# Mixture of experts in blocks of 32 tokens on four column groups, first and second layers of neighbouring experts alternated

## Chip, cores, metric

The kernel runs on one core of a Trainium2 chip. The metric is the device time of the whole program in microseconds; lower is better. The time before is 4253.74 us, the median of three runs (4252.82 to 4256.19).

## What is computed

A block of a transformer with a mixture of experts, followed by two layers of another block. The change is in the mixture of experts: 512 tokens of 1024 values, each sent to 4 of 32 experts, so 2048 rows in all. Cut to what matters:

```
logits = h @ w_router + b_router
top_val, top_idx = lax.top_k(logits, TOP_K)
gates = softmax(top_val)
# assignments are sorted by expert and cut into blocks of one expert each; for a block (tok_b, e):
xb = h[tok_b]
u = xb @ w1[e] + b1[e]                      # 1024 -> 2048
glu = minimum(u[:, 0::2], 7.0)
lin = clip(u[:, 1::2], -7.0, 7.0)
act = glu * sigmoid(1.702 * glu) * (lin + 1.0)
y = act @ w2[e] + b2[e]                     # 1024 -> 1024
out[token] += gate * y
```

All of it is float32. The weights of one expert are 12 MB, those of all 384 MB, and each is read once.

## The kernel before

Stages follow each other with a barrier between them. The front (modulation, projections, recurrence) ends before 1060 us; `router` makes for each expert the number of its blocks (`nblki`), for each block the list of its tokens (`list`), and for each token and choice the row of its result (`slot`). `experts` computes the blocks, `combine` gathers the results by `slot`, adds them with their gates and normalizes. Then come two layers of the second block, which the change does not touch.

In `experts` a block has 64 rows of one expert. Each engine runs a loop over the 32 experts and in it a loop over the expert's blocks, whose number is read from memory; blocks are counted through in a register, and semaphores order the engines.

SyncE streams the weights: `raw` is a ring of 16 slots of 1 MB (`RING`), an expert has 12 pieces (`piece_source`: four with the first half of the first layer, four with its second half, four with the second layer). A slot is loaded anew when the last block of its expert has used it (`used`, L1308).

POOL gathers the rows of the next block from `expert_in` in HBM (`xrow`, 64 rows of 4 KB, L1327), after it has computed their index (L1333), and makes `pick` (L1336), the selection of the expert's bias.

TensorE takes a block in one go: bias (L1369), first layer (L1382), transposes of the activations `arow` (L1388), second layer (L1382 too), transposes of the next block's rows (L1356, L1358). The tokens are the stationary operand, 128 inputs by 64 tokens; the array is used as two column groups, each of which gives 64 partitions of the result with another half of the 1024 columns:

```
for h in range(2):
    part = slice(HT * h, HT * h + HT)
    ...
    mm = pe.matmul(o, x, M["raw"][:, slot, k, h * 512:(h + 1) * 512], ...)
```

The profile shows each such float32 matmul as two instructions. VectorE reads the result and clamps it (L1473, L1474), combines (L1477, L1480), ScalarE has the sigmoid (L1441, with a table load), copies the transposed activations (`aT`, L1447), the transposed rows (`xT`, L1430) and the result (`yrow`, L1456), and issues two writes of the result to `expert_out` (L1426). There is one buffer of each. A block waits until the writes of the one before have landed, before `yrow` is filled again.

`expert_out` is cleared in the front (L478), in four writes of 4 MB.

## Time and profile before

| | |
|---|---|
| median of 3 runs | 4253.74 us (4252.82 to 4256.19) |
| the profiled execution, its time | 4251.69 us |
| its span, first to last instruction | 4249.7 us |
| mean granted TensorE clock | 0.874 |
| TensorE matmul busy | 3319.1 us, 78% of the span |
| TensorE weight load busy | 2128.4 us |
| VectorE, ScalarE, POOL busy | 1567.0, 1008.2, 109.2 us |
| moved by DMA | 636.98 MB, mean 150 GB/s |

A clock of 1.0 is 2.4 GHz, 0.5 is 1.2 GHz. Busy TensorE includes the time in which a matmul is on its way through the array, so it isn't work at the array's peak. PE stands for TensorE, PEld for its weight loads, DVE for VectorE, ACT for ScalarE; ACTq and SPq are the DMA queues of ScalarE and SyncE.

### The profile page before, as it was taken

To read this page: it belongs to the slowest core of one execution; us is meant where nothing else is said; L and a number is where in the kernel's file an instruction comes from. 1 tells how busy PE (TensorE), PEld (TensorE's weight loads), DVE (VectorE), ACT (ScalarE), POOL (GpSimd) and SP (SyncE) were. 2 spreads that over 40 slices of the span, in tenths; PEclk is the share of its full clock that TensorE was granted. 3 is DMA by queue.
4 is the path that set the end of the run, shared out by engine and by line. 5 is a ranking of instruction groups with operands and counts; after the bars stand their busy time and mean duration, and the time that the engine had idled before them with its cause. 6 is when DMAs were issued, how large, how long until landed. Compare 5 with 4: busy or idle time off the path is not lost. (4 is left out here: it accounts for less than half of the span.)

```text
span 4249.7 us, 64075 instructions
## 1 busy us (share of the span) xinstructions
PE 3319.1 (78%) x25287; PEld 2128.4 (50%) x25288; DVE 1567.0 (37%) x2526; ACT 1008.2 (24%) x1766; POOL 109.2 (3%) x207
## 2 busy tenths in 40 slices
PE   4897576474289988999999537977699569878797
PEld 1776476463233222333333126865487458665585
DVE  5536656653211110111111345443533236336332
ACT  1332212211011111111111022342522223325321
POOL 0000000000000000000000100000000000000000
PEclk8998687687599999999999768996999789969898
DMA  9520000002559899998969713320031133200321
GB/s 338 187 108 2 2 3 3 2 3 82 226 184 347 329 398 401 399 381 302 364 218 384 283 63 102 88 41 1 21 109 50 63 109 96 53 13 1 99 80 60
DMA packets 248120, 636.98 MB, mean 150 GB/s; under 512 B 29940, under 2 KB 69620, under 8 KB 246868
## 3 DMA queue, kind: packets, MB, share of 16 engines
q1 hardware_dynamic: 230626, 586.83, 38.6%
q10 hardware_dynamic: 11044, 25.67, 1.7%
q0 software_dynamic: 6224, 21.24, 1.6%
q8 instruction: 169, 2.77, 0.3%
q14 instruction: 57, 0.47, 0.0%
HBM read 593.58 MB, written 40.11 MB: 149 GB/s over the span
## 5 line engine op out<-in xcount | busy, mean ns | idle before, releaser
L1382 PE MATMUL ps<-raw,ex_xT 128*64 128x512 f32 x3072 | 704.4, 603 | 32.5 <-DMA raw<-in_w_dram 32.4
L1382 PEld LDWEIGHTS ps<-raw,ex_xT 128*64 128x64 f32 x3072 | 206.0, 137 | 437.2 <-issue 367.6
L1473 DVE TENSOR_SCALAR ex_gl<-ps 128x256 f32<-128x256 f32 x96 | 40.8, 425 | 1038.8 <-PE ps L1382 1038.8
L1382 PE MATMUL ps<-raw,ex_aT 128*64 128x512 f32 x1536 | 353.2, 597 | 13.7 <-DMA raw<-in_w_dram 12.6
L1382 PEld LDWEIGHTS ps<-raw,ex_aT 128*64 128x64 f32 x1536 | 104.1, 136 | 217.4 <-issue 185.0
L1701 PE MATMUL ps<-zhi,hh_z 128*128 128x512 f32 (+1 forms) x448 | 170.2, 380 | 28.3 <-DVE zlo L1809 28.3
L2262 PE MATMUL ps<-uhi,u_hh 128*128 128x512 f32 x384 | 151.4, 394 | 49.5 <-DVE ulo L2308 49.5
L2308 DVE TENSOR_TENSOR ulo<-oT,uhi 128x2048 fp32r<-128x2048 f32 x36 | 82.5, 2293 | 256.3 <-ACT uhi L2285 256.3
L1703 PE MATMUL ps<-zhi,hl_z 128*128 128x512 f32 (+1 forms) x448 | 169.7, 379 | 0.0
L1702 PE MATMUL ps<-zlo,hh_z 128*128 128x512 f32 (+1 forms) x448 | 169.6, 379 | 0.0
L2264 PE MATMUL ps<-uhi,u_hl 128*128 128x512 f32 x384 | 150.8, 393 | 0.0
L2263 PE MATMUL ps<-ulo,u_hh 128*128 128x512 f32 x384 | 150.8, 393 | 0.0
L2285 ACT ACTIVATE uhi<-oT 128x2048 fp32r<-128x2048 f32 x36 | 69.0, 1916 | 292.2 <-PE ps L2264 271.1
L1447 ACT ACTIVATE ex_aT<-ps 128x256 f32<-128x256 f32 x96 | 36.9, 384 | 420.2 <-PE ps L1388 420.2
L1813 DVE TENSOR_TENSOR zlo<-oT,zhi 128x1024 fp32r<-128x1024 f32 (+1 forms) x64 | 74.6, 1166 | 132.6 <-ACT zhi L1738 132.0
L1738 ACT ACTIVATE zhi<-oT 128x1024 fp32r<-128x1024 f32 (+1 forms) x64 | 64.9, 1013 | 210.1 <-PE ps L1703 152.8
L1441 ACT ACTIVATE ex_arow<-ex_gl 128x256 f32<-128x256 f32 x96 | 40.0, 416 | 313.5 <-DVE ex_gl L1473 313.5
L176 PE MATMUL ps<-small,mem 128*128 128x128 f32 x32 | 7.3, 421 | 135.7 <-PEq L154 135.7
L1701 PEld LDWEIGHTS ps<-zhi,hh_z 128*128 128x128 f32 x448 | 85.1, 190 | 44.4 <-DVE zlo L1809 29.1
L2262 PEld LDWEIGHTS ps<-uhi,u_hh 128*128 128x128 f32 x384 | 73.1, 190 | 65.5 <-DVE ulo L2308 50.3
L2112 ACT ACTIVATE za<-ps,nsa_nm 128x256 f32<-128x256 f32 (+3 forms) x160 | 81.3, 513 | 100.9 <-DVE nsa_nm L2136 100.9
L2075 PE MATMUL ps<-small,za 128*128 128x128 f32 x544 | 83.9, 285 | 17.1 <-DVE za L2147 17.1
(560 smaller groups left out, 6421.5 us busy)
## 6 DMA issues: line engine op xcount, KB each, us to landing
raw<-in_w_dram SPq DMA_DIRECT2D x384, 1024.0 KB, 18.2
oT<-in_w_in_dram SPq DMA_DIRECT2D x64, 512.0 KB, 3.6
mT<-in_w_ada_dram SPq DMA_DIRECT2D x12, 2048.0 KB, 17.3
oT<-in_w_in_dram SPq DMA_DIRECT2D x24, 1024.0 KB, 5.3
expert_out<-xn SPq DMA_DIRECT2D x4, 4096.0 KB, 16.2
expert_out<-ex_yrow ACTq DMA_DIRECT2D x98, 128.0 KB, 6.3
modb<-in_w_in_dram SPq DMA_DIRECT2D x10, 1024.0 KB, 6.6
oT<-in_w_mem_kv_dram SPq DMA_DIRECT2D x8, 1024.0 KB, 6.8
```

The costliest lines, as they stand in the source:

```text
L1382: mm = pe.matmul(o, x, M["raw"][:, slot, k, h * 512:(h + 1) * 512], start=(s >= 8 and kk == 0), stop=(kk == 7))
L1701: pe.matmul(o, x_hi, w_hi, start=(kk == 0), stop=False)
L1702: pe.matmul(o, x_hi, w_lo, start=False, stop=False)
L1703: last = pe.matmul(o, x_lo, w_hi, start=False, stop=(kk == KD - 1))
L1813: dve.tensor_tensor(lo[q % nh][cut], raw[q % nr][cut], hi[q % nh][cut].bitcast(F32), ALU.subtract).then_inc(lo_done, 1)
L2075: mm = pe.transpose(ps[:, 4 + x, b * P:(b + 1) * P], Z["p"][:, i % NB, x, b * P:(b + 1) * P], S("ident"))
L2112: act.activation(Z["p"][:, i % NB, x, 0:u["n"]], ps[:, (i % 2) * 2 + x, 0:u["n"]], ACT.Exp, bias=Z["nm"][:, i % 4, x:x + 1], accum_out=Z[" ...
L2262: pe.matmul(o, xh[:, kk, at], hi[q % nh][:, k, :], start=(part != 1 and k == 0), stop=False)
L2263: pe.matmul(o, xh[:, kk, at], lo[q % nh][:, k, :], start=False, stop=False)
L2264: mm = pe.matmul(o, xl[:, kk, at], hi[q % nh][:, k, :], start=False, stop=(kk == last_k))
L2285: act.activation(hi[q % nh][:, :, :], raw[q % nr][:, :, :], ACT.Copy).then_inc(hi_done, 1)
L2308: dve.tensor_tensor(lo[q % nh][:, :, :], raw[q % nr][:, :, :], hi[q % nh][:, :, :].bitcast(F32), ALU.subtract).then_inc(lo_done, 1)
```

## The change

A block has 32 rows (`BT`), so `expert_out` has 96 blocks of 32 rows at most (`MAXB`), and the clearing is three writes. The array is used as four column groups: the same 128 x 32 of tokens is loaded for each, and each has another quarter of the 1024 columns, 256 in a matmul of the first layer. In the second layer the 256 are taken in two halves of 128, with a bank for each. The bias is two matmuls of 256 columns, high and low part, for each half of the first layer.

The loop over the blocks of an expert is cut in two: `hidden(e)` does the first layer and leaves the activations in `arow`, which has 32 places; `result(e)` does the second layer. Every engine runs `hidden(0)`, `hidden(1)`, `result(0)`, `hidden(2)`, `result(1)` and so on, and the order in which the pieces are loaded into the ring follows that.

The rows come as 128 pieces of 1 KB (quarter j of the token's row on partitions 32 j to 32 j + 31). POOL gathers them into `land` and copies them to one of four places of `xrow`; VectorE copies that to `xin`, and two transposes make all of `xT`. The activations go through `ain` in the same way (ScalarE copies, two transposes). `yrow` has eight places, and POOL issues the writes of the results, four for a block, waiting before them for the writes of the block before. VectorE makes `pick`, once for each expert. The buffers lie in `x`, which is free in this stage.

Lines of the diff, in the order of SyncE, POOL, TensorE, ScalarE, VectorE, buffers:

```diff
-MAXB = 64
+BT = 32
+MAXB = SEQ * TOPK // BT + E
...
-                if nb + 2 <= n < nb + 6:
+                if nb + 2 <= n < nb + 2 + BT * MAXB // 1024:
...
-                last = pe.matmul(ps[0:64, 3, 0:MAXB], R["who"][:, j, :], R["where"][:, j, :], start=(j == 0), stop=(j == JK - 1))
+                for part in range(4):
+                    last = pe.matmul(ps[BT * part:BT * part + BT, 3, 0:MAXB + 4], R["who"][:, j, :], R["where"][:, j, :],
+                                     start=(j == 0), stop=(j == JK - 1))
...
+def first_pieces(A):
+    return [piece_source(A, q // 8, q % 8) for q in range(RING)]
...
+    NS, HEAD, NP, EU = RING, 8, 12, 4
+    HELD, YS, XS = 32, 8, 4
+    WIDE, OUT, ROWS, ACTS = (0, 1), (2, 3), 4, 5
...
+            def load(slot, e, s):
+                sp.dma_start(M["raw"][:, slot, :, :], piece_source(A, e, s)).then_inc(raw_in[slot], 16)
+            def reload(g, j):
+                through1.add(blocks_of(sp, g + 1))
+                through2.add(blocks_of(sp, g))
+                w1, w2 = through1.now(MAXB), through2.now(MAXB)
+                for r in range(NP):
+                    slot = (HEAD + NP * j + r) % NS
+                    if r < 8:
+                        sp.wait_ge(used1, w1 * 8 + r + 1)
+                    else:
+                        sp.wait_ge(used2, w2 * 4 + r - 8 + 1)
+                    if r < 4:
+                        load(slot, g + 2, r + 4)
+                    elif r < 8:
+                        load(slot, g + 1, r + 4)
+                    elif j < 5:
+                        load(slot, g + 3, r - 8)
+                    else:
+                        load(slot, g + 2, r)
...
+            w = through1.now(MAXB)
+            for s in range(8):
+                sp.wait_ge(used1, w * 8 + s + 1)
+                if s < 4:
+                    load(s, 0, 8 + s)
+                else:
+                    load(s, 2, s - 4)
+            with sp.Fori(0, 7) as i:
                 for j in range(EU):
...
+                    reload(i * EU + j, j)
+            reload(28, 4)
+            reload(29, 5)
...
+            pool.sem_inc(freed, YS - 1)
+            b1, b2, b3 = Blocks(pool, "pool_blocks1"), Blocks(pool, "pool_blocks2"), Blocks(pool, "pool_asked", 4)
+            xs, ys = Slots(pool, "pool_x", XS), Slots(pool, "pool_y", YS)
+            def gather(w, count):
+                pool.tensor_tensor(M["index"][:, :], R["list"][:, bass.ds(w, 1)], M["none"][:, :], ALU.add).then_inc(indexed, 1)
                 pool.wait_ge(stored, 16)
...
+                pool.wait_ge(indexed, count)
+                pool.indirect_dma_start(M["land"][:, :], None, rows_in.rearrange("t (j c) -> (t j) c", j=4),
+                                        bass.IndirectOffsetOnAxis(ap=M["index"][:, :], axis=0)).then_inc(gathered, 16)
+            def keep(w):
+                pool.wait_ge(gathered, w * 16 + 16)
+                pool.tensor_copy(M["xrow"][:, bass.ds(xs.now(), 1), :], M["land"][:, :].unsqueeze(1)).then_inc(ready, 1)
+                pool.wait_ge(ready, w + 1)
+                xs.step()
+            def rows_ahead(e):
                 with pool.Fori(0, blocks_of(pool, e)) as _:
...
+                    w = b1.now()
                     pool.wait_ge(turned, w + 1)
...
+                    keep(w + 2)
+                    gather(w + 3, b3.now(MAXB + 3))
+                    b3.add(1)
+                    b1.add(1)
+            def write(w, slot):
+                for j in range(4):
+                    y = M["yrow"][BT * j:BT * j + BT, bass.ds(slot, 1), :].rearrange("p a c -> p (a c)")
+                    pool.dma_start(rows_out[bass.ds(w * BT, BT), j * 256:(j + 1) * 256], y).then_inc(written, 16)
+            def results(e):
+                with pool.Fori(0, blocks_of(pool, e)) as _:
+                    w = b2.now()
+                    pool.wait_ge(y_out, w * 2 + 4)
+                    pool.wait_ge(written, w * 64 + 64)
+                    pool.sem_inc(freed, 1)
+                    write(w, ys.now())
+                    ys.step()
+                    b2.add(1)
+            pool.wait_ge(stored, 16)
+            write(0, YS - 1)
+            gather(0, 1)
+            keep(0)
+            gather(1, 2)
+            keep(1)
+            gather(2, 3)
+            rows_ahead(0)
+            with pool.Fori(0, E - 1) as e:
+                rows_ahead(e + 1)
+                results(e)
+            results(E - 1)
+            w = b2.now(MAXB)
+            pool.wait_ge(written, w * 64 + 64)
+            pool.wait_ge(gathered, w * 16 + 48)
...
+            def turn_act(w):
+                pe.wait_ge(loaded, w + 1)
+                for p in range(2):
+                    mm = pe.transpose(ps[:, ACTS, p * P:(p + 1) * P], M["ain"][:, p * P:(p + 1) * P], eye)
+                mm.then_inc(at, 1)
+            def hidden(e, parity, at_piece, landed):
+                pe.wait_ge(picked, e + 1)
                 with pe.Fori(0, blocks_of(pe, e)) as _:
...
+                    w = b1.now()
+                    for p in range(2):
+                        pe.wait_ge(read, w * 2 + p + 1)
+                        for half in range(2):
+                            pe.matmul(ps[:, WIDE[p], 0:256], M["pick"][:, parity, :], M["b12"][:, half, p, :], start=(half == 0), stop=False)
+                        for s in range(4 * p, 4 * p + 4):
+                            if s in (0, 2):
+                                pe.wait_ge(x_out, w * 2 + s // 2 + 1)
+                            slot = (at_piece + s) % NS
+                            pe.wait_ge(raw_in[slot], landed + 16 * ((at_piece + s) // NS + 1))
+                            for k in range(2):
+                                kk = 2 * (s % 4) + k
+                                for j in range(4):
+                                    mm = pe.matmul(ps[BT * j:BT * j + BT, WIDE[p], 0:256], M["xT"][:, kk % 2, kk // 2, :],
+                                                   M["raw"][:, slot, k, j * 256:(j + 1) * 256], start=False, stop=(kk == 7))
+                            mm.then_inc(used1, 1)
+                            if s == 6:
+                                turn_rows(w + 1)
+                    b1.add(1)
+            def result(e, at_piece, landed):
+                with pe.Fori(0, blocks_of(pe, e)) as _:
+                    w = b2.now()
+                    for h in range(2):
+                        pe.wait_ge(y_out, w * 2 + h + 1)
+                        for s in range(4):
+                            if h == 0 and s in (0, 2):
+                                pe.wait_ge(at_out, w * 2 + s // 2 + 1)
+                            slot = (at_piece + s) % NS
+                            if h == 0:
+                                pe.wait_ge(raw_in[slot], landed + 16 * ((at_piece + s) // NS + 1))
+                            for k in range(2):
+                                kk = 2 * s + k
+                                for j in range(4):
+                                    mm = pe.matmul(ps[BT * j:BT * j + BT, OUT[h], 0:P], M["aT"][:, kk, :],
+                                                   M["raw"][:, slot, k, j * 256 + h * P:j * 256 + (h + 1) * P], start=(kk == 0), stop=(kk == 7))
+                            if h == 1:
+                                mm.then_inc(used2, 1)
+                        if h == 0:
+                            mm.then_inc(y_prod, 1)
+                            turn_act(w + 1)
+                    b2.add(1)
             turn_rows(0)
...
+            hidden(0, 0, 0, 0)
+            hidden(1, 1, HEAD, 0)
+            turn_act(0)
+            result(0, HEAD + 8, 0)
+            def pair(g, j, landed):
+                hidden(g + 1, (j + 1) % 2, HEAD + NP * j, landed)
+                result(g, HEAD + NP * j + 8, landed)
...
+            with pe.Fori(1, 7) as i:
                 for j in range(EU):
...
+                    pair(i * EU + j, j, i * (16 * EU * NP // NS))
+            for j in range(3):
+                pair(7 * EU + j, j, 7 * (16 * EU * NP // NS))
+            result(E - 1, HEAD + NP * 3, 7 * (16 * EU * NP // NS))
...
+            def act_loaded(v):
+                act.wait_ge(acted, v * 2 + 2)
+                act.wait_ge(at, v)
+                act.activation(M["ain"][:, :], M["arow"][:, bass.ds(held.now(), 1), :].rearrange("p a c -> p (a c)"), ACT.Copy).then_inc(loaded, 1)
+                held.step()
+            def rows_turned(v, half):
+                act.wait_ge(turned, v + 3)
+                act.wait_ge(used1, v * 8 + 6 + 2 * half)
+                j = slice(2 * half, 2 * half + 2)
+                act.activation(M["xT"][:, :, j, :], ps[:, ROWS, 0:256].rearrange("p (i j t) -> p i j t", i=2, j=4)[:, :, j, :],
+                               ACT.Copy).then_inc(x_out, 1)
+            def act_turned(v, half):
+                act.wait_ge(at, v + 1)
+                act.wait_ge(used2, v * 4 + 2 + 2 * half)
+                act.activation(M["aT"][:, 4 * half:4 * half + 4, :], ps[:, ACTS, half * P:(half + 1) * P].rearrange("p (k t) -> p k t", k=4),
+                               ACT.Copy).then_inc(at_out, 1)
+            def hidden(e):
                 with act.Fori(0, blocks_of(act, e)) as _:
...
+                    w = b1.now()
                     def sigmoid(p):
...
+                        act.wait_ge(capped, w * 2 + p + 1)
...
+                    rows_turned(w + 1, 0)
+                    rows_turned(w + 1, 1)
                     sigmoid(1)
...
+                    b1.add(1)
+            def result(e):
+                with act.Fori(0, blocks_of(act, e)) as _:
+                    w = b2.now()
+                    act_loaded(w + 1)
+                    act.wait_ge(y_prod, w + 1)
+                    act.wait_ge(freed, w + 1)
+                    act.activation(M["yrow"][:, bass.ds(ys.now(), 1), 0:P].rearrange("p a c -> p (a c)"), ps[:, OUT[0], 0:P], ACT.Copy).then_inc(y_out, 1)
+                    act_turned(w + 1, 0)
+                    act_turned(w + 1, 1)
+                    act.wait_ge(used2, w * 4 + 8)
+                    act.activation(M["yrow"][:, bass.ds(ys.now(), 1), P:2 * P].rearrange("p a c -> p (a c)"), ps[:, OUT[1], 0:P], ACT.Copy).then_inc(y_out, 1)
+                    ys.step()
+                    b2.add(1)
...
+            result(0)
+            with act.Fori(1, E - 1) as e:
+                hidden(e + 1)
+                result(e)
+            result(E - 1)
...
+            def line(v):
+                dve.wait_ge(ready, v + 1)
+                dve.wait_ge(turned, v + 2)
+                dve.tensor_copy(M["xin"][:, :], M["xrow"][:, bass.ds(xs.now(), 1), :].rearrange("p a c -> p (a c)")).then_inc(lined, 1)
+                xs.step()
+            def hidden(e, parity):
+                dve.tensor_tensor(M["pick"][:, parity, :], S("eye32")[:, bass.ds(e, 1)].to_broadcast([P, P]), S("quarters"), ALU.mult).then_inc(picked, 1)
                 with dve.Fori(0, blocks_of(dve, e)) as _:
...
+                    w = b1.now()
+                    for p in range(2):
...
+                        dve.wait_ge(used1, w * 8 + 4 * p + 12)
...
+                        if p == 0:
+                            line(w + 1)
+                    held.step()
+                    b1.add(1)
+            line(0)
+            with dve.Fori(0, E // 2) as i:
+                for j in range(2):
+                    hidden(i * 2 + j, j)
+            dve.wait_ge(acted, b1.now(MAXB) * 2)
+            dve.sem_inc(acted, 2)
...
+                    M["arow"] = sb(s, "ex_arow", [P, 32, 256])
+                    M["gl"] = sb(s, "ex_gl", [P, 2, 2, P])
+                    M["xin"] = sb(s, "ex_xin", [P, 256])
+                    M["ain"] = sb(s, "ex_ain", [P, 256])
+                    lent = x[:, :, :].rearrange("p t d -> p (t d)")
+                    M["yrow"] = lent[:, 0:2048].rearrange("p (a c) -> p a c", c=256)
+                    M["xrow"] = lent[:, 2048:3072].rearrange("p (a c) -> p a c", c=256)
+                    M["land"] = lent[:, 3072:3328]
+                    M["xT"] = lent[:, 3328:3584].rearrange("p (i j t) -> p i j t", i=2, j=4)
+                    M["aT"] = lent[:, 3584:3840].rearrange("p (k t) -> p k t", k=KD)
+                    M["sg"] = lent[:, 3840:4096].rearrange("p (a c) -> p a c", c=P)
...
```

## Rows read from the trace of the kernel before

**Rows 1.** The page: span, and its costliest groups (count, busy us, mean ns, idle).

```profile
span 4249.7 us, 64075 instructions
...
L1382 PE MATMUL ps<-raw,ex_xT 128*64 128x512 f32 x3072 | 704.4, 603 | 32.5 <-DMA raw<-in_w_dram 32.4
...
L1382 PE MATMUL ps<-raw,ex_aT 128*64 128x512 f32 x1536 | 353.2, 597 | 13.7 <-DMA raw<-in_w_dram 12.6
```

**Rows 2.** Stretches: busy us of each engine, granted clock, DMA share, GB/s.

```profile
1176.50:1184.70 8.20, 1.35 (x9) 1.24 (x9) 0.00 (x0) 0.00 (x0) 1.67 (x3) 0.50 0.25 64
1184.70:2386.60 1201.90, 1154.66 (x5329) 382.37 (x5328) 155.71 (x384) 196.38 (x337) 72.22 (x143) 0.99 0.90 342
```

**Rows 3.** Timeline of TensorE, one whole block whose weights are in the ring.

```profile
1435.23 0.49 PE L1369 MATMUL ps<-ex_b,ex_pick 128*128 128x512 f32 x1
1435.65 7.09 PE L1382 MATMUL ps<-raw,ex_xT 128*64 128x512 f32 x32
1442.67 0.51 PE L1369 MATMUL ps<-ex_b,ex_pick 128*128 128x512 f32 x1
1443.11 5.37 PE L1382 MATMUL ps<-raw,ex_xT 128*64 128x512 f32 x24
...
1448.77 1.94 PE L1382 MATMUL ps<-raw,ex_xT 128*64 128x512 f32 x8
...
1458.83 0.50 PE L1369 MATMUL ps<-ex_b,ex_pick 128*128 128x512 f32 x1
```

**Rows 4.** Timeline of TensorE in a block that begins an expert.

```profile
1402.49 0.50 PE L1369 MATMUL ps<-ex_b,ex_pick 128*128 128x512 f32 x1
...
1403.20 1.94 PE L1382 MATMUL ps<-raw,ex_xT 128*64 128x512 f32 x8 [0.20 <-DMA raw<-in_w_dram]
```

**Rows 5.** Timeline of TensorE at 39 us and at 395 us.

```profile
39.55 1.92 PE L406 MATMUL ps<-mT,cpad 128*32 128x512 f32 x16
41.47 1.98 PE L398 MATMUL ps<-part,mixing 128*128 128x512 f32 x4
...
395.60 1.10 PE L778 MATMUL ps<-unit_xy,unit_xt 64*64 64x64 f32 x32
396.53 1.10 PE L778 MATMUL ps<-unit_xt,unit_xy 64*64 64x64 f32 x32
```

**Rows 6.** Timeline of ScalarE, its queue and POOL, the same two blocks.

```profile
1403.38 1.14 ACTq L1426 DMA_DIRECT2D expert_out<-ex_yrow  x2
...
1405.70 1.28 ACT L1441 ACT_TABLE_LOAD   x1 [2.49 <-issue]
...
1415.46 0.40 POOL L1336 TENSOR_TENSOR ex_pick<-small 128x128 fp32r<-128x128 f32 x1 [14.71 <-PE ps L1369]
...
1431.61 0.18 POOL L1333 TENSOR_TENSOR ex_index<-list,ex_none 64x1 uint32<-64x1 uint32 x1 [15.74 <-PE ps L1358]
...
1432.54 0.93 POOL L1327 DMA_INDIRECT ex_xrow<-expert_in,ex_index  x1 [0.76 <-POOL ex_index L1333]
...
1437.58 1.28 ACT L1441 ACT_TABLE_LOAD   x1 [1.64 <-issue]
```

**Rows 7.** Timeline of the queues of ScalarE and POOL where the experts end.

```profile
2386.37 1.13 ACTq L1426 DMA_DIRECT2D expert_out<-ex_yrow  x2
...
2393.94 0.95 POOL L1503 DMA_INDIRECT c_row<-expert_out,row_slot  x1 [0.30 <-issue]
...
2395.19 0.93 POOL L1503 DMA_INDIRECT c_row<-expert_out,row_slot  x1 [0.30 <-issue]
```

**Rows 8.** Gather of the rows: durations, and from issue to landing.

```profile
L1327 POOL DMA_INDIRECT ex_xrow<-expert_in,ex_index x49: 927/932/1080, 1179.2 to 2356.6; - x49
...
DMA to landing us min/median/max: 3.6/6.9/8.7
```

**Rows 9.** Writes of the results: durations, and from issue to landing.

```profile
L1426 ACTq DMA_DIRECT2D expert_out<-ex_yrow x98: 481/489/610, 1176.9 to 2387.0; - x98
...
DMA to landing us min/median/max: 2.3/6.3/7.4
```

More of the change, by code:

```diff
@@ L480, in _ @@
             sp.wait_ge(par_in, 16 * len(params))
[L481 removed]
+            sp.wait_ge(cleared, 16 * (BT * MAXB // 1024))
         @block.tensor
@@ L1415, in _ @@
-            turn_rows(0)
-            with pe.Fori(0, E // EU) as i:
+            b1, b2 = Blocks(pe, "pe_blocks1"), Blocks(pe, "pe_blocks2")
+            pe.sem_inc(used1, 8)
+            pe.sem_inc(used2, 4)
+            pe.sem_inc(turned, 2)
+            pe.sem_inc(read, 2)
+            pe.sem_inc(y_out, 2)
+            eye = S("ident")
+            def turn_rows(w):
+                pe.wait_ge(lined, w + 1)
+                for i in range(2):
+                    mm = pe.transpose(ps[:, ROWS, i * P:(i + 1) * P], M["xin"][:, i * P:(i + 1) * P], eye)
+                mm.then_inc(turned, 1)
@@ new lines, in _ @@
+            rows_turned(0, 0)
+            rows_turned(0, 1)
+            hidden(0)
+            hidden(1)
+            act.wait_ge(acted, 2)
+            act.activation(M["ain"][:, :], M["arow"][:, bass.ds(held.now(), 1), :].rearrange("p a c -> p (a c)"), ACT.Copy).then_inc(loaded, 1)
+            held.step()
+            act_turned(0, 0)
+            act_turned(0, 1)
+            result(0)
[3 more added lines that the diff above has]
+            result(E - 1)
```

253 lines of the change are left out of this document (71 added, 182 removed).

## Prediction

> **What bounds the kernel now.** I read the page first. The span is 4249.7 us, and the two costliest groups are both L1382, the matmuls of the experts: 704.4 and 353.2 us [rows 1]. So I cut the stage of the experts out with stretches: from the first bias matmul at 1184.7 us to the issue of the last writes at 2386.6 us, TensorE is busy 1154.7 of 1201.9 us at a granted clock of 0.99, and the DMA engines are busy for 0.90 of it at 342 GB/s; VectorE, ScalarE and POOL are mostly idle [rows 2]. Two things are near their limit together. The timeline separates them. Where the weights are already in the ring, the first bias matmul of one block and of the next stand 23.60 us apart (1435.23 to 1458.83), and no row between them waits [rows 3]. Where every block is a new expert, TensorE waits for the weights before each piece, and the distance is 32.74 us (1402.49 to 1435.23) [rows 4]. Twelve pieces of 1 MB in 32.7 us are 385 GB/s, 2.73 us for a piece.
>
> The 23.60 us come out of their parts. A round (two instructions side by side, 512 columns; a float32 matmul is two instructions, so a step over 128 inputs is two rounds) takes 0.43 us: 16 rounds follow each other from 1435.65. 48 rounds are 20.64; a bias and its change of array shape costs 0.57 (1435.65 + 16 x 0.43 = 1442.53 to 1443.11); the two transposes of the activations 0.51 (1443.11 + 12 x 0.43 = 1448.27 to 1448.77); the transposes of both kinds 1.31. 20.64 + 2 x 0.57 + 0.51 + 1.31 = 23.60 [rows 3].
>
> **How many blocks.** The counts come from the inputs: running the routing of the reference gives the rows of each expert. In blocks of 64 it makes 20 experts of one block, 8 of two, 4 of three: 48, which is what the trace has: 3072 instructions of the first layer, 64 a block, since each float32 matmul is two [rows 1]. In blocks of 32 it makes 6 experts of one block, 14 of two, 7 of three, one of four, 2 of five, 2 of six: 81.
>
> With no ring at all, each expert would cost the larger of TensorE and weights: 20 x 32.7 + 8 x 47.2 + 4 x 70.8 = 1315. With an endless ring: 48 x 23.6 = 1133. Measured is 1201, so the ring of 16 leaves 68 of 182, a share of 0.37, of the unevenness. I use that share again below; that it carries over is my choice.
>
> **The change part by part.**
>
> *Matmuls of the experts.* A step over 128 inputs now is four matmuls of 32 tokens side by side. The front of this kernel has that shape: 16 instructions of 32 tokens by 512 columns, in four column groups, take 1.92 us from start to start with the next kind, four rounds of about 0.43, the rest the change of shape [rows 5]. So a round of 256 columns is 0.217, 32 rounds of it in the first layer 6.94 us. A round of 128 columns would be half of that, 0.108, but four matmuls must also be issued in it: the fastest long sequence here is 32 instructions in 0.93 us (395.60 to 396.53), 29 ns each [rows 5], so 0.117; 32 rounds are 3.74. Biases: 2 x 0.57 = 1.14 (two matmuls of 256 columns for one of 512). Transposes, two places with two each: 2 x 0.51 = 1.02. A block is 12.84 us, and 81 are 1040, against 1133 before. This alone would be a gain of 93.
>
> The long sequence of [rows 5] shows 29 ns an instruction. The Trainium skill ("TensorE: Matmul & The Clock Gate", section "Wait — 56ns, not 53.3ns?") names about 62 ns a matmul where the sequencer's own code decodes them; by that, 256 of them would be 15.9 us a block and the kernel over 4500 us, by the rows they are 10.7. The row decides, and the trace does not agree with the page's case.
>
> *Weights.* The same 384 pieces: 32 x 32.7 = 1047 at most. The order of loads follows the alternated loops; four pieces of the ring stay ahead as before. No gain, no loss of its own.
>
> *DVE, ACT.* Halves of 128 columns instead of 256, below 0.42 us each, two chains a block. Before a sigmoid stands a table load of 1.28 us once a block [rows 6]; it runs while TensorE does 4 us of the first layer. The alternation takes every wait for a just finished activation off TensorE. Cover enough: 0. If the copy loops also got a table load, TensorE would wait about 1 us a block there; no row shows one for a loop of copies.
>
> *POOL.* Here the change adds work, and order. Before, POOL did per block one index, one gather, one pick: 0.18 + 0.76 + 0.93 + 0.40 [rows 6]. Now it does for each block: copy of the landed rows 0.40 (by the pick's size), index 0.18, gap 0.76, gather 0.93, the gap after a gather 0.30 [rows 6, 7], about 0.2 of registers (my estimate, from gaps of the same size between its rows): 2.8. And it issues the four writes of results, which ScalarE issued as two. No row has a plain DMA issued by POOL. From below, ScalarE's: two in 1.14 and one alone 0.49, so one every 0.65 [rows 6, 9]; from above, POOL's own gathers, one every 1.25 us [rows 7]. They differ in who makes the descriptors, and POOL is the nearer; a plain write reads no indices, so I take 1.12. Four: 4.5. Work of POOL: 7.3 a block, 591 for 81.
>
> Then its waits. In a run of blocks of one expert a new gather is waited for before the next (landing median 6.9 us after the issue starts, least 3.6), and all writes of a block before those of the next (6.3, least 2.3) [rows 8, 9]. Minus the issue of 0.94: 6.0 + 5.3 = 11.3 under load, 2.7 + 1.4 = 4.1 without. DMA is busy for 0.90 [rows 2]; with 0.8 under load, 9.8 for each block behind the first of its expert, 49 of them: 480. The first of each finds its gather and the last writes landed, because POOL did the other loop in between. Entering a loop with a count read from memory costs 0.85 (ScalarE's gap before its table load is 2.49 us where an expert begins, 1.64 where it goes on [rows 6]); POOL enters two an expert: 1.6. POOL's chain: 591 + 480 + 51 = 1122. It is above both TensorE's 1040 and the weights' 1047.
>
> Behind POOL hangs TensorE: rows of block w come from its copy, made while no write is being waited for; results have eight buffers, but the rows only three blocks of lead, and POOL does them in the order rows, results, rows.
>
> *Sum by expert*, larger of 12.84 n, 32.7 and 7.3 n + 9.8 (n - 1) + 1.6: one or two blocks 32.7 (20 experts, 654), three 43.1 (302), four 60.2, five 77.3 (155), six 94.4 (189): 1359. Floor 1122, plus 0.37 x 237 = 88: 1210. Against 1201: +9.
>
> *Ends.* At the start POOL writes the empty block (4 x 1.12) before it gathers, and TensorE waits for that gather: +5. At the end four writes and the landing of the last, 4.5 + 5.3, against ScalarE's issue of 1.13 at 2386.37 and a landing [rows 7, 9]: +6. The clearing writes of the front (three for four) and the router's few elements: under 1 us, in stretches where TensorE is busy.
>
> Total +20 on the profiled execution's own 4251.7: 4272. It stands 2.0 below the median of 4253.74, so against the median it is +18, 0.4%. I count 0.2%, 8.5 us, as what a measurement can tell.
>
> On the writes the Trainium skill says the same by another way: "DMA: Bandwidth & Descriptors", section "SWDGE vs HWDGE vs iDMA", has plain transfers belong on the SP and ACT queues, since hardware builds their descriptors, and POOL builds its own in software. By its 1.0 against 0.6 us to the first byte four writes would be 1.6 us later than on ScalarE; no run here yet shows it.
>
> **Rivals.**
> 1. *POOL's chain sets the pace* (the forecast): 4272, from 4240 (0.7 of the landings under load: sum 1335, floor 1088) to 4306 (writes at 1.24: sum 1383, floor 1163). What speaks against it is only that its margin over TensorE and the weights is small. Chance 0.42.
> 2. *POOL's writes are cheap, padding decides; faster.* At 0.65 a write a block is 5.4: three blocks 38.5 (TensorE), four 52.6, five 67.8, six 83.0: 1278, floor 1047, 1133. With ends +7: 4252 - 68 + 7 = 4191. With 0.95 a write the same working gives 4223, so the sign turns near 1.05 a write, or with landings some 2 us shorter. For it: POOL's gather takes 0.93 for 64 rows and 0.95 for 128, so it isn't work per row [rows 6, 7]. Against: then it is a fixed price, and POOL pays it four times. Chance 0.38, mostly 4190 to 4240.
> 3. *More than that.* Writes at 1.3 and all landings loaded: 8.0 a block, waits 11.3: sum 1445, floor 1253, 1325: 4387; half way 4330. Waits of TensorE for rows may also lower its clock, which was 0.50 where it was busy 1.35 of 8.2 us [rows 2]. Chance 0.18.
> 4. *Issue of matmuls binds.* With twice the 29 ns of [rows 5], since stationary and moving operands here come four by four, 256 instructions a block take 14.9 us for 10.7: 17.0 a block, 1380 for 81, so 4252 + 179 = 4431 or more. The row speaks against it. Chance 0.02.
>
> **Numbers.** Faster by over 0.2%: 0.38 of rival 2 and 0.02 of the first: 0.40. Within 0.2%: 0.10, lower part of the first. Slower: 0.50. The range of 8 in 10 runs from 4195 (the cheap writes but for their end) to 4330; the forecast's own is 4240 to 4306.
>
> **What would show it.** Right: in POOL's queue rows of writes of about 1 us each, and in the chain of waits POOL behind its own writes and gathers; TensorE's longest waits for rows (`lined`) in experts of three and more blocks; its blocks at 12.8 us otherwise. Wrong: POOL's writes near 0.6, TensorE waiting for nothing but weights, DMA at 400 GB/s through. Rounds of 256 columns over 0.25 us would make the sum wrong from its first term; rows reaching TensorE late in experts of one block, from its order.

## The result, and the profile after

The changed kernel takes 4296.9 us (median of 4 runs, 4293.5 to 4303.6) beside 4254.4 for the kernel before (4252.8 to 4256.2): a ratio of 1.0103, 95% interval 1.0091 to 1.0115. It is slower by 42.5 us where the prediction had 18. The profiled execution took 4293.5 us, its span 4291.7. One execution of each of two kernels below ran far longer than their others (13927 and 4612 us), and they are left out of the medians.

**Where the 42 us of the span lie.** From the first bias matmul to the end of the last matmul of the experts it was 1200.8 us and is 1230.1: 29.3 more. The work ahead of it is 3.2 us longer, the work behind it 9.6. The prediction had 9 for the stage and 11 for the two ends (5 and 6). So the sum of the ends was about right, and 20 us in the stage were not foreseen. The start of the stage is not a sharp number: it lies at 1187.9, 1191.4 and 1193.5 us in the changed kernel and in two of the kernels below (`unrolled`, `body8`) that run the same instructions up to there, so 3.2 can't be told from 5.

The stage in the changed kernel, as stretches (busy us of PE, PEld, DVE, ACT, POOL, granted clock, DMA share, GB/s), beside [rows 2]; then one block of the first layer and one of the second:

```profile
1187.90:2418.00 1230.10, 1088.42 (x21386) 691.87 (x21386) 208.40 (x760) 216.18 (x732) 293.01 (x567) 0.94 0.87 332
...
1602.70:1611.25 8.55, 8.53 (x134) 4.65 (x134) 1.37 (x5) 0.59 (x2) 3.59 (x7) 1.00 1.02 407
1852.42:1856.50 4.08, 4.08 (x132) 3.56 (x130) 0.00 (x0) 1.46 (x5) 0.00 (x0) 1.00 1.02 409
```

TensorE is busy 66 us less than before, as the first term of the sum wanted, but in a stage that is 29 us longer. A block is 8.55 + 4.06 = 12.6 us at the full clock (4.06 is the median of the second part within an expert; the one shown took 4.08), the prediction had 12.84. 81 x 12.6 = 1020. So 210 us of the stage are not the work of the matmuls: TensorE is idle for 142 (1230.1 - 1088.4), and the rest is matmuls that took longer than at the full clock, for which the lower clock below is one reason. The groups of the page that answer to [rows 1], with POOL's:

```profile
span 4291.7 us, 102819 instructions
...
q8 instruction: 247, 4.05, 0.4%
...
L1466 PE MATMUL ps<-raw,x 128*32 128x256 f32 x10368 | 639.7, 393 | 21.2 <-issue 11.1
...
L1488 PE MATMUL ps<-raw,x 128*32 128x128 f32 x10368 | 333.6, 283 | 41.7 <-DMA raw<-in_w_dram 22.0
...
L1397 POOL DMA_DIRECT2D expert_out<-x x328 | 165.7, 505 | 925.1 <-issue 567.2
```

A write that POOL issues takes 0.505 us, as long as one that ScalarE issued [rows 9], not the 1.12 of the forecast. Matmuls wait in part for "issue", which means that the profile shows nothing that they wait for. This did not stand in that column in [rows 1]. The waits of the stage (us in total, times, longest) say how much:

```profile
POOL expert_out L1397 <- issue: 242.6, 66, 28.0
POOL x L1381 <- DMA x<-expert_in,ex_index: 209.3, 52, 7.0
POOL expert_out L1397 <- DMA expert_out<-x: 206.8, 36, 8.6
...
POOL expert_out L1397 <- ACT x L1564: 121.3, 17, 27.9
...
PE ps L1457 <- issue: 47.8, 31, 6.8
...
PE ps L1439 <- DVE ex_xin L1591: 26.8, 4, 10.1
...
PE ps L1488 <- DMA raw<-in_w_dram: 22.0, 13, 2.4
...
PE ps L1488 <- issue: 18.5, 34, 3.5
```

Two waits are new. At four places TensorE waits for rows (L1439, the transposes of `xin`), 26.8 us, which is what the forecast was about. The larger sum is "issue". The timeline of TensorE shows what it looks like (start, us, and in brackets the idle time before):

```profile
1673.74 1.96 PE L1488 MATMUL ps<-raw,x 128*32 128x128 f32 x64
1682.49 0.79 PE L1457 MATMUL ps<-ex_b,ex_pick 128*128 128x256 f32 x2 [6.79 <-issue]
1683.21 1.93 PE L1466 MATMUL ps<-raw,x 128*32 128x256 f32 x14
1687.19 3.21 PE L1466 MATMUL ps<-raw,x 128*32 128x256 f32 x28 [2.06 <-issue]
```

Between the last matmul of expert 11 and the first bias of expert 13 lie 7 us. TensorE's own register instructions stand in the trace only at their end, so it shows no wait for a semaphore; that it had no instructions is what the experiments below test. At this place TensorE's loop jumps back: the body holds four pairs `hidden(g + 1)`, `result(g)`, and the next pass begins. The same gap stands at 1567, 1813, 1977 and 2135 us, at all five jumps: 6.5 to 6.8 us on the rows of the matmuls, 6.8 to 7.1 on those of the weight loads (PEld), which start a little earlier. Gaps at jumps are given below as the weight loads show them. Within 45 us behind each there are one or two more without a semaphore, of 2.1 to 3.5 us on the matmuls (at 1687 in the fence) and 2.8 to 3.8 on the weight loads. All of these together are 55 us in which the matmuls stand still. The instruction queue moves 80 packets of 16 KB in this stage, where the kernel before moved 4. Two of the 80 fall into the gap of the fence (1675.7 to 1682.5) and one into the next on the weight loads (1684.3 to 1687.2).

The third part is the clock: the mean over the stage is 0.94, before it was 0.99 [rows 2]. The granted clock falls to 0.50, which is 1.2 GHz, in 18 stretches of 3.4 to 13.7 us, twelve of them just behind one of those gaps or a wait for rows (1679.2 to 1692.8 behind the one of the fence). Inside such stretches TensorE is busy with matmuls for 103 us, before for 15.

### The profile page after: what moved, and what is told of

It reads as the page before. It is cut to its first block and busy times, and to the rows that moved or that the text cites. A ratio compares the mean times of both kernels' runs of the same rounds, so it can differ in the third digit from the quotient of the medians.

```text
span 4291.7 us, 102819 instructions
## 1 busy us (share of the span) xinstructions
PE 3251.2 (76%) x41434; PEld 2439.2 (57%) x41435; DVE 1617.6 (38%) x2902; ACT 1027.2 (24%) x2164; POOL 334.7 (8%) x640
## 5 line engine op out<-in xcount | busy, mean ns | idle before, releaser
L1466 PE MATMUL ps<-raw,x 128*32 128x256 f32 x10368 | 639.7, 393 | 21.2 <-issue 11.1
L1466 PEld LDWEIGHTS ps<-raw,x 128*32 128x32 f32 x10368 | 318.5, 112 | 260.2 <-issue 52.6
L1602 DVE TENSOR_SCALAR ex_gl<-ps 128x128 f32<-128x128 f32 x162 | 47.2, 292 | 922.2 <-PE ps L1466 922.2
L1488 PE MATMUL ps<-raw,x 128*32 128x128 f32 x10368 | 333.6, 283 | 41.7 <-DMA raw<-in_w_dram 22.0
L1488 PEld LDWEIGHTS ps<-raw,x 128*32 128x32 f32 x10368 | 289.7, 114 | 84.0 <-issue 61.8
L1397 POOL DMA_DIRECT2D expert_out<-x x328 | 165.7, 505 | 925.1 <-issue 567.2
L1546 ACT ACTIVATE x<-ex_gl 128x128 f32<-128x128 f32 x162 | 50.2, 310 | 393.8 <-DVE ex_gl L1602 382.5
L1531 ACT ACTIVATE x<-ps 128x128 f32<-128x128 f32 x164 | 45.4, 278 | 365.3 <-PE ps L1439 290.4
L1457 PE MATMUL ps<-ex_b,ex_pick 128*128 128x256 f32 x324 | 84.0, 342 | 50.5 <-issue 47.8
L1457 PEld LDWEIGHTS ps<-ex_b,ex_pick 128*128 128x128 f32 x324 | 50.0, 194 | 113.8 <-issue 113.8
```

Of the source, the lines that this page charges most:

```text
L1397: pool.dma_start(rows_out[bass.ds(w * BT, BT), j * 256:(j + 1) * 256], y).then_inc(written, 16)
L1457: pe.matmul(ps[:, WIDE[p], 0:256], M["pick"][:, parity, :], M["b12"][:, half, p, :], start=(half == 0), stop=False)
L1466: mm = pe.matmul(ps[BT * j:BT * j + BT, WIDE[p], 0:256], M["xT"][:, kk % 2, kk // 2, :], M["raw"][:, slot, k, j * 256:(j + 1) * 256], star ...
L1488: mm = pe.matmul(ps[BT * j:BT * j + BT, OUT[h], 0:P], M["aT"][:, kk, :], M["raw"][:, slot, k, j * 256 + h * P:j * 256 + (h + 1) * P], star ...
```

## Experiments

The theories at the start. F: TensorE waits for its own instructions at each jump back and shortly behind it. P, the forecast: POOL's chain of writes, landings and gathers sets the excess. W: the weights and their ring set it. Times are medians in us, ratios are against the kernel before on the same chip, which took 4256.8 us in the group of `unrolled`, `body8`, `onewrite` and `unrolled_onewrite`, 4257.4 in that of the two `ring18`, `before16` and `unrolled_legal`, 4252.3 in that of the two `ring12`, `deep` and `unrolled_deep`, and 4254.4 beside the changed kernel. A difference of two times from different groups is uncertain by these few us, so those within a group count for more.

### 1. TensorE's loop written out, and with twice the body

```diff
 # unrolled
-            for j in range(1, EU):
-                pair(j, j, 0)
-            with pe.Fori(1, 7) as i:
-                for j in range(EU):
-                    pair(i * EU + j, j, i * (16 * EU * NP // NS))
-            for j in range(3):
-                pair(7 * EU + j, j, 7 * (16 * EU * NP // NS))
+            for g in range(1, E - 1):
+                pair(g, g % EU, (g // EU) * (16 * EU * NP // NS))
 # body8: the same loop with 8 in place of EU
+            with pe.Fori(1, 3) as i:
+                for j in range(8):
+                    pair(i * 8 + j, j, i * (16 * 8 * NP // NS))
```

> TensorE's loop over the experts is written out, so its program runs straight on and never jumps back over four experts; everything else is as in the changed kernel. Theory F (TensorE waits for its own instructions after each jump back: six gaps of 3 to 7 us where no semaphore is late, then gaps of 2.7 and 2.8 us one or two blocks later, some 60 us in all): the gaps at the jumps go, 4237 to 4262 us, and the instruction packets of queue 8 still come all through the stage. Theory P (POOL's chain of writes and gathers sets the excess): no change, 4290 to 4302 us. Theory W (weights and ring): no change either.

> TensorE's loop body holds eight pairs of stages in place of four, so it jumps back once in the stage and leaves the loop once, where the changed kernel does this six times in the traced stretch. Theory F: if the cost sits at the jumps, some two thirds of the saving of the written-out loop, 4255 to 4275 us. If it sits in running through code that is not held near the engine (a gap at each stretch of so many instructions), no gain, 4290 to 4302. Theory P: 4290 to 4302.

Measured: written out 4253.6, ratio 0.9993 (0.9983 to 1.0002); body of eight pairs 4262.2, ratio 1.0007 (0.9998 to 1.0017). Five jumps cost 43.3 us by the medians and 47 by the ratios (1.10%), 8.7 to 9.4 a jump; the one jump of `body8` costs 8.6 (4262.2 - 4253.6, in one group). With the loop written out the five gaps of 7 us are gone; with eight pairs there is one of 7.4, at 1819 us. The written-out program runs just as much code from memory (68 packets in the stage), and its largest gap without a semaphore is 2.3 us on the matmuls and 3.3 on the weight loads. So it is the jump that costs, not that code has to be fetched. Theory F holds. Not all of the gaps come back as time, and the traces show where it goes: the matmuls' waits without a semaphore fall from 76.9 us to 17.9, and their waits for weights rise from 32.0 to 57.5.

### 2. Is it the jump, or the size of the body?

A ring of 18 slots repeats its pattern after three pairs, one of 12 after each pair; this gives bodies of other lengths with the same work. The activations have 16 places in the kernels with 18 slots. In the kernel with three pairs the place of `pick` no longer follows the expert, so every other pass adds the bias of a neighbouring expert; the instructions and their waits are the same. Only the main lines of the edits are shown.

```diff
-RING = 16
+RING = 18    # or 12, with the order of loads to match
-            with pe.Fori(1, 7) as i:
-                for j in range(EU):
+            with pe.Fori(1, 10) as i:     # ring18_body3;  Fori(1, 5), 6 pairs: ring18_body6
+                for j in range(3):        # ring12_body2:  Fori(1, 15), 2 pairs
 # before16, in the kernel before
-            with pe.Fori(0, E // EU) as i:
-                for j in range(EU):
+            with pe.Fori(0, 2) as i:
+                for j in range(16):
```

> The ring has 18 slots, so that the pattern of slots repeats after three pairs of stages in place of four; TensorE's loop body is three pairs, some 1660 instructions in place of some 2210 (the trace has 276 rows for a block of the first layer and 266 for one of the second, and about ten around them). The activations have 16 places in place of 32. The Trainium skill (Runtime: NRT & Kernel Launch, section Instruction fetch mechanics) gives an instruction buffer that the longer body does not fit in and this one does. Theory F in that form: the jumps cost nothing and queue 8 brings no packets in the loop; 4240 to 4262 us, near the written-out loop's 4253.6. If instead a jump back itself costs some 7 us, whatever the body's size, the nine jumps here cost more than the six before: 4290 to 4330. If the ring were what costs, the two more slots give a few us at most.

> The same ring of 18 with six pairs in TensorE's loop body, some 3300 instructions; otherwise equal to the run with three. Theory F: four jumps at 7 to 9.5 us come back, 25 to 40 us more than the body of three, 4270 to 4295, and queue 8 brings packets all through the stage. A jump with a price of its own, whatever the size: less than the body of three, since it jumps back four times and not nine. Theory P: equal to the body of three.

> The kernel before with one change: the loop body of TensorE has 16 experts in place of 4, some 3700 instructions in place of some 920, so it no longer fits. Theory F: one jump back in the stage, 5 to 12 us, and packets of queue 8 all through; 4255 to 4270 against 4256.8, part of it hidden behind the weights. If the fetch is a matter of this kernel's four narrow column groups and not of the body's size: no change.

> A ring of 12 slots, whose pattern repeats after one pair, so that the loop body of TensorE can be two pairs, some 1100 instructions. The runs so far have a body of some 920 that is fetched once (the kernel before) and bodies of 1660 and more that are fetched anew in each iteration, with 7 to 9 us at each jump and 2.5 to 3 us once more. If the limit lies above 1100: no packets of queue 8 in the loop, no gaps at the jumps, and faster than the ring of 12 with four pairs by 30 to 45 us. If it lies below: 14 jumps in place of 6, slower than with four pairs by 50 to 80 us. The smaller ring costs both the same: weights come later, some 20 to 60 us more than the ring of 16.

> The control for it: the ring of 12 with four pairs in the body, some 2210 instructions. Gaps at six jumps as in the changed kernel, 4310 to 4360 us by the smaller ring. Theory W (weights and the ring set the excess) wants the upper end or more; where the fetch and POOL set it, the ring costs little, 4300 to 4320.

| TensorE's body | instructions | jumps | time, ratio | gaps at the jumps |
|---|---|---|---|---|
| before, 4 experts | 920 | 7 | 4254.4 | none |
| ring of 12, 2 pairs | 1100 | 13 | 4280.4, 1.0063 (1.0048 to 1.0079) | none |
| ring of 18, 3 pairs | 1660 | 8 | 4298.7, 1.0103 (1.0087 to 1.0118) | 8, of 7.0 to 9.1 us |
| ring of 16, 4 pairs (the change) | 2210 | 5 | 4296.9, 1.0103 | 5, of 6.8 to 7.1 |
| ring of 12, 4 pairs | 2210 | 5 | 4328.7, 1.0174 (1.0158 to 1.0189) | 5, of 7.0 to 7.1 |
| ring of 18, 6 pairs | 3310 | 3 | 4259.2, 0.9995 (0.9985 to 1.0006) | 3, of 7.1 to 7.2 |
| before, 16 experts | 3700 | 1 | 4266.8, 1.0022 (1.0012 to 1.0033) | 1, of 4.8 |

The instructions are counted from the trace: a block of the first layer has 276 rows on TensorE and its queue, one of the second 266, and some ten registers and branches around them; a block of the kernel before has some 230. My expectation for the body of three pairs was wrong: I had it stay held, and it does not; so was the one for the body of six, which I had slower than that of three. The eight jumps of the one against three of the other cost 39.5 us, 7.9 each. That a jump costs whatever the body's size falls with the body of two pairs: thirteen jumps and no gap. It is 48.2 us faster than four pairs in the same ring, 9.6 for each of the five jumps that go. In the kernel before the one jump of the long body goes with 9.4 us (4266.8 - 4257.4). Its timeline at such a place, between `result(7)` and `hidden(9)`, and then the body of three pairs, whose jump lies before 1603:

```profile
1558.75 2.23 PE L1484 MATMUL ps<-raw,x 128*32 128x128 f32 x64
1561.96 0.49 PE L1453 MATMUL ps<-ex_b,ex_pick 128*128 128x256 f32 x2 [0.97 <-issue]
1562.38 3.66 PE L1462 MATMUL ps<-raw,x 128*32 128x256 f32 x64
```

```profile
1593.86 1.95 PE L1491 MATMUL ps<-raw,x 128*32 128x128 f32 x64
1603.14 0.79 PE L1460 MATMUL ps<-ex_b,ex_pick 128*128 128x256 f32 x2 [7.33 <-issue]
```

The first jumps in 0.97 us, registers and the count of blocks included, the second in 7.33. And the line of the instruction queue on their pages (packets, MB, share), two pairs and then three:

```profile
q8 instruction: 179, 2.93, 0.3%
```

```profile
q8 instruction: 257, 4.21, 0.4%
```

In the stage itself the body of two pairs brings 12 packets, the body of three 89, the written-out loop 68. 31 pairs of some 552 instructions in packets of 256 are 67, so these packets are TensorE's program. Each jump back brings some packets more than the written-out loop has: 12 for five jumps, 21 for eight, 6 for three, 2 for one, so 2.0 to 2.6 a jump. My reading is that this is code fetched ahead behind the jump and then dropped. The Trainium skill ("Runtime: NRT & Kernel Launch", section "Instruction fetch mechanics") says that fetch is sequential, that blocks are 16 KiB or 256 instructions, and that a taken branch stalls when its target isn't in the current window of two pages. The runs agree with the first two. The third does not hold for TensorE as it stands: the body of two pairs jumps back over some 1100 instructions, more than four such blocks, and between 1383 and 2373 us, with all its jumps, no packet starts. The section's size for TensorE is 2048 instructions. A body of 1660 was fetched anew in each pass, so a loop can't use all of that; with two packets fetched ahead it would need 1660 + 512, which is over 2048 (an estimate from the packets a jump above and the section's figures). What a loop body may have lies between 1100 and 1660.

For theory W: four slots fewer cost 31.8 us (4328.7 - 4296.9; 30 by the ratios) with the same five jumps. Two slots more are worth about 20: the ring of 18 with six pairs is 3.0 us faster than the ring of 16 with eight (4262.2 - 4259.2) though it jumps twice more, at 8.6 each. My expectations had a few us for them. So the ring is worth something in the changed kernel. It is as large as before the change and does not explain the difference; what it is worth in the kernel before was not run.

### 3. POOL: one write a block, and more rows ahead

The contiguous write leaves out the places that the results need: it moves the same bytes and only shows what the target's shape costs. Only the main lines are shown.

```diff
 # onewrite: contiguous target; the quarters of a row land in other places
-                for j in range(4):
-                    y = M["yrow"][BT * j:BT * j + BT, bass.ds(slot, 1), :].rearrange("p a c -> p (a c)")
-                    pool.dma_start(rows_out[bass.ds(w * BT, BT), j * 256:(j + 1) * 256], y).then_inc(written, 16)
+                y = M["yrow"][:, bass.ds(slot, 1), :].rearrange("p a c -> p (a c)")
+                pool.dma_start(rows_out[bass.ds(w * BT, BT), :].rearrange("t (j c) -> (t j) c", j=4), y).then_inc(written, 16)
 # unrolled_legal: the right places, one write
+                pool.dma_start(rows_out[bass.ds(w * BT, BT), :].rearrange("t (j c) -> j t c", j=4), y).then_inc(written, 16)
 # deep: more rows ahead
-    HELD, YS, XS = 32, 8, 4
+    HELD, YS, XS = 32, 8, 8
-                    keep(w + 2)
-                    gather(w + 3, b3.now(MAXB + 3))
+                    keep(w + 6)
+                    gather(w + 7, b3.now(MAXB + 7))
```

> POOL writes a block's results with one DMA of 128 KB instead of four of 32 KB; the same bytes, but the quarters of a row land in other places, so the output's values are not the reference's. Theory P: POOL has 3 x 0.66 = 2.0 us less to issue a block and the four late rows (27 us) go in part, 4255 to 4280 us, and TensorE's gaps at the loop's jumps stay as they are. Theory F: the gaps at the jumps stay and they are most of the excess, so 4285 to 4298 us.

> Both edits together: TensorE's loop written out and one write a block (output's values not the reference's). If the two causes are independent, the savings add: F and P each being right gives 4205 to 4240 us, below the kernel before. If the waits for instructions had only hidden POOL's lateness, the sum is smaller than the parts.

> TensorE's loop written out, and one write a block whose target is described in three dimensions (quarter, token, column), so the results land where the reference's need them; the same bytes in the same rows of 1 KB. Both causes right: as the written-out loop with the contiguous single write, 4215 to 4230 us, some 0.8% below the kernel before. If the contiguous target was what made the single write cheap, and not that POOL issues one in place of four, 4235 to 4254.

> Only the deeper stock of rows, TensorE's loop as in the changed kernel. Theory P: 4262 to 4275 us, as one contiguous write a block gave (4272.6), with the gaps at TensorE's jumps unchanged. If the contiguous write gained by its lighter traffic and not by POOL's time, no gain: 4290 to 4298.

> TensorE's loop written out, and POOL keeps seven blocks of rows ahead in place of three (eight places for them in a buffer of their own); the four writes a block stay as they are. Theory P in its present form (POOL spends 8 us on each block of results within an expert, most of it on the landing of the writes before, while TensorE needs 4.0, so it comes late with the rows of the expert after next; the price is 27 to 32 us of waits at four places): the four waits go and the clock drops behind them, 4215 to 4230 us. If POOL is too slow on average and not only late behind long experts, the waits only come later, 4240 to 4254.

| kernel | TensorE's loop of four | written out |
|---|---|---|
| four writes | 4296.9, 1.0103 (1.0091 to 1.0115) | 4253.6, 0.9993 (0.9983 to 1.0002) |
| one contiguous write | 4272.6, 1.0037 (1.0026 to 1.0049) | 4221.6, 0.9914 (0.9897 to 0.9931) |
| one write in three dimensions | | 4254.3, 0.9994 (0.9985 to 1.0003) |
| seven rows ahead | 4278.8, 1.0058 (1.0042 to 1.0073) | 4229.7, 0.9947 (0.9933 to 0.9961) |

The two causes add: 1.10% from the loop and 0.45% from the rows ahead make 1.55%, and both together give 1.56%. Within one group the loop's five jumps are worth 51.0 us with one contiguous write (4272.6 - 4221.6) and 49.1 with seven rows ahead (4278.8 - 4229.7), 10 a jump. Seven rows ahead in the loop of four pairs came out 4 us above my range. The single write in the right places gains nothing. So the number of writes that POOL issues is not the price. What counts is how far apart the blocks of results of one expert are on POOL, over 49 such pairs: 8.0 us with four writes, 8.1 with the one in three dimensions, 6.2 with the contiguous one, 7.9 with seven rows ahead; TensorE makes one in 4.0 to 4.1. POOL's timeline in the changed kernel, for the six blocks of expert 6:

```profile
1512.11 2.42 POOL L1397 DMA_DIRECT2D expert_out<-x  x4 [5.10 <-issue]
1519.58 0.50 POOL L1397 DMA_DIRECT2D expert_out<-x  x1 [5.05 <-ACT x L1564]
1520.23 1.75 POOL L1397 DMA_DIRECT2D expert_out<-x  x3 [0.15 <-issue]
1527.04 2.40 POOL L1397 DMA_DIRECT2D expert_out<-x  x4 [5.06 <-DMA expert_out<-x]
1531.92 0.50 POOL L1397 DMA_DIRECT2D expert_out<-x  x1 [2.48 <-ACT x L1564]
...
1541.53 2.40 POOL L1397 DMA_DIRECT2D expert_out<-x  x4 [7.20 <-DMA expert_out<-x]
1551.99 0.50 POOL L1397 DMA_DIRECT2D expert_out<-x  x1 [8.06 <-DMA expert_out<-x]
...
1555.48 0.40 POOL L1381 COPY x<-x 128x256 f32 x1 [1.09 <-issue]
```

and TensorE's at the same time:

```profile
1544.41 2.80 PE L1466 MATMUL ps<-raw,x 128*32 128x256 f32 x48
1556.48 0.69 PE L1439 MATMUL ps<-small,ex_xin 128*128 128x128 f32 x2 [9.27 <-DVE ex_xin L1591]
```

POOL issues a block's four writes in 2.4 us and then stands 2.5 to 8 us until they have landed. (Where the view names ScalarE's copy L1564, that copy had ended at 1515.15 and 1523.33, long before POOL went on at 1519.58 and 1531.92; what POOL also waits for there are its writes.) For six blocks it takes 42.3 us from the first write to the last, TensorE made them in 25.3 (1505.65 to 1530.96) and is in the middle of expert 8 when its rows run out; POOL copies the next at 1555.48, after the last write. The landing is what differs between the two single writes (the list of DMAs: KB each, median us from issue to landing), first the contiguous one (`onewrite`), then the other (`unrolled_legal`):

```profile
expert_out<-x POOLq DMA_DIRECT2D x82, 128.0 KB, 5.5
```

```profile
expert_out<-x POOLq DMA_DIRECT2D x82, 128.0 KB, 7.2
```

With seven rows ahead POOL is no faster, but the stock carries TensorE over a long expert: none of its waits for rows is left among those over 2.5 us. The stage of the kernel with both edits:

```profile
1189.10:2354.10 1165.00, 1074.17 (x21386) 682.97 (x21386) 208.18 (x760) 216.09 (x732) 298.96 (x579) 0.96 0.91 351
```

It is 1165 us, 36 less than before the change. This kernel leaves nothing out, and at 4229.7 us it is 0.5% faster than the kernel before. What TensorE still waits for there is mostly weights:

```profile
PE ps L1465 <- DMA raw<-in_w_dram: 36.7, 30, 2.3
PE ps L1487 <- DMA raw<-in_w_dram: 26.7, 17, 2.2
PE ps L1456 <- issue: 12.0, 31, 2.1
```

## Why the prediction was wrong, step by step

**Right.** *Matmuls*: 12.84 us a block forecast, 12.6 measured; the small difference is the round of 128 columns, which came every 0.109 us, four instructions in it, and not every 0.117. So rival 4 falls, and the 62 ns a matmul that the Trainium skill ("TensorE: Matmul & The Clock Gate", section "Wait — 56ns, not 53.3ns?") has for decoding by the sequencer's own code did not show here: it was 27. *Weights*: no gain or loss of their own in the changed kernel (32.0 us of waits for 45.0); the share of 0.37 was not tested. *DVE and ACT hide*: yes; the 48 table loads of before [rows 6] are even down to 2. *Ends*: 5 + 6 forecast, 3.2 + 9.6 measured. *Where TensorE would wait for rows*: `lined`, in and behind long experts, as said. The direction, slower, and the range held, but for a reason that the sum did not have (below).

**Mis-sized: POOL's chain.** I had 1122 us. With the rows of after it is writes 81 x 2.41 = 195, their landings 207, gathers with copy, index and gaps 84 x 2.8 = 235, their landings 209: 846. The four writes cost 2.4 and not 4.5, rival 2's price, because I took the indirect gather as the nearer row when ScalarE's plain write was. So POOL does not set the pace. Of the forecast's signs of being wrong the first came, POOL's writes near 0.6 us; the second, TensorE waiting for nothing but weights, did not. What POOL costs comes from order: it is late behind an expert of many blocks. That is 0.45% with the loop as it is and 0.46% with it written out, so 19 us (18 and 24 by the medians), where the forecast had POOL behind the whole excess. The Trainium skill's 1.0 against 0.6 us to the first byte ("DMA: Bandwidth & Descriptors", section "Specifications") is about another interval, which no run here shows; in issue time POOL's 0.505 and ScalarE's 0.489 [rows 9] hardly differ.

**The step that failed: a term that was not there.** The part on the matmuls costed each instruction by its execution and its issue, and not where it comes from. The change takes TensorE's loop body from some 920 to some 2210 instructions. That no longer stays near the engine, and each of five jumps back costs some 9 us (7.9 to 10.2 in the pairs of kernels of one group): 43 to 47 together, shown by writing the loop out, by eight pairs, by the ring of 18 and by the ring of 12. No rival had it. Without it the changed kernel is at 4253.6, inside what a measurement tells from no change, and my forecast of slower would have been wrong in direction: it was right by a cause that I had not seen.

**Rival 2** had the price of the writes and gave 4191. With the jumps and the late rows taken out it is 4229.7, 39 us above. Of these 7 are the ends (4.4 + 9.7 in this kernel, for 7). The rest is in the stage: 1165 and not 1133. Part of it may be the clock, whose mean is 0.96 against the 0.99 of [rows 2]: TensorE is busy for 75 us at the lower level, before for 15. Were that work twice as fast at the upper level, it would be up to 30 us (an estimate from these two numbers). The waits for weights are 63.4 us, before 45.0. No run separates the two, so it stays open how much each has.

## What to carry to other kernels

When a change splits instructions into narrower ones or puts more stages into one unrolled pass, count the instructions of the loop body, not only their time. Above a limit that lay between 1100 and 1660 here every jump back cost the kernel 8 to 10 us; with a body below it or with no loop at all no such gap stood in the trace. A queue that waits for the landing of its own writes was paced here by that landing, with four writes as with one (8.0 and 8.1 us a block); if it also fetches inputs, give the inputs a stock that lasts through its longest run of outputs.

## What the runs showed of the hardware

- Gaps without a semaphore stand on TensorE where its loop of some 1660 instructions or more jumps back: 7.0 to 9.1 us on the weight loads (6.8 once), then in the changed kernel once or twice 2.8 to 3.8 us within the next 45 us; with one jump in a body of 16 experts of the kernel before it was 4.8 us. The loop of some 1100 instructions jumped in 0.97 us at the place shown.
- Straight code that is fetched all through (68 packets of 16 KB in 1190 us, with 343 GB/s on the DMA engines) shows no cost: the matmuls' waits without a semaphore are 17.9 us in all, and 26.2 where the loop of some 1100 instructions is held.
- A plain write issued by POOL takes 0.505 us, one every 0.65, like ScalarE's. One write of 128 KB to a contiguous target takes 0.56 us and lands in 5.5; with a target in three dimensions it takes 0.72 and lands in 7.2.
- Four matmuls of 32 tokens by 128 columns side by side take 0.11 us, so TensorE issues one every 27 ns in such a row, with a load of the stationary operand for each.
